# Attention scores and values as split three-term products in a two-layer decoder trunk

## The chip, the cores and the metric

The kernel runs on one core of one Trainium2 chip. The metric is device time in microseconds (us) from the launch to the last output. The kernel before was timed three times: 1607.34, 1608.2 and 1609.05 us, median 1608.2 us.

## The reference

A decoder trunk of two layers over 256 positions of width 1024, in fp32. Each layer has a feed-forward block, a token mixer of three recurrent branches, cross-attention into 256 memory tokens, and a second feed-forward block; each is followed by a LayerNorm. The part that matters here is the cross-attention with 4 heads of width 256:

```
q = (x @ wq).reshape(bsz, seq, XA_HEADS, XA_HEAD_DIM)
k, v = jnp.split(mem @ wkv, 2, axis=-1)
s = jnp.einsum('bshd,bmhd->bhsm', q, k) * (XA_HEAD_DIM ** -0.5)
p = jax.nn.softmax(s, axis=-1)
o = jnp.einsum('bhsm,bmhd->bshd', p, v).reshape(bsz, seq, D_MODEL)
return o @ wo
```

Inputs, output and weights are fp32.

## The kernel before

Activations stay on the chip. Weights stream in pieces of 128 x 1024 numbers through a ring of six raw slots. For nearly every piece ScalarE (ACT) rounds it into `ring_hi` (a ring of three slots, type fp32r) and VectorE (DVE) subtracts that from the raw piece and writes the rest into `ring_lo` (L1829). TensorE (PE) then multiplies in three terms (`mm3`, L733 to L737): high by high, high by low, low by high, all of type fp32r. Activations are split in the same way: ACT copies a result out of its PSUM bank into a rounded tile, DVE subtracts that from the bank into a low tile.

Two products are not split: the scores (L1349, `qT` against `kmT`) and the values (L1365, `vm` against `attn_pT`). Their four operands are copied out of PSUM by ACT alone, as plain fp32 (`k_evac`, `v_evac`, `q_evac`, `p_evac`), and PE takes them as fp32 matmuls.

Each engine has one program, written out by hand in the order in which it runs; engines wait for one another by counting semaphores. So an instruction that waits holds up everything behind it on its engine. Four PSUM banks (0 to 3) go round among the results (`claim`, `released`); a bank may be taken again when the semaphore that `released` names has counted its reader. In a layer the stretch of interest runs, on PE, as follows: the memory is turned; the keys in four chunks of two pieces each ("k0" to "k3", pieces a and b); value chunk v0; the RWKV output projection ("rw0", "rw1"); v1; the mixer's output projection; v2; LayerNorm 1 beside v3; the queries q0 to q3, with the scores of heads 0 and 1 between q1, q2 and q3; then, after q3:

```
turn_p(0)  scores(2)  turn_p(1)  values(0)  scores(3)
project(0, 0)  turn_p(2)  values(1)  project(0, 1)  turn_p(3)  values(2) ...
```

`turn_p` transposes a head's softmax weights into a bank; `project` is a piece of the output projection ("wo0a", "wo0b", "wo1a", ...) and first waits for the low half of a head's output (`o_evac`, L2497).

DVE's program in the same stretch is mainly `lo_to` (low halves of weight pieces, in order, up to the piece named), with the RWKV normalisation of the token mixer (L2434 to L2459, two reciprocals of 128 x 512 among it), the merge of the branches, LayerNorm 1, the score maxima (L2481, L2482) and the normalisation of the softmax weights (`normalise`, L2487, L2489). After LayerNorm 1 GpSimd (POOL) scales the token copy of x in four steps of 128 x 1024 (L2567, L2568), while the queries are multiplied.

Of the kernel before, what the change touches and what calls it, by code (L numbers as in the profile page):

```python
# [24 lines left out]
P = 128  # L25
D = 1024
# [139 lines left out]
def trunk(nc, io, consts, out):  # L166
    with ExitStack() as ctx:
# [78 lines left out]
        merged = view(reg_a, 2048, ND, T)  # L246
        BK = view(reg_a, 4096, NW, NC, 2, C)
        attn_p = view(reg_a, 0, XH, NT, M)
        attn_pT = view(reg_a, 2048, XH, 2, T)
        oT = [rounded("oT_hi", a_at, 4096, ND, T), rounded("oT_lo", w_at, 8192, ND, T)]  # L250

        cosT = view(reg_r, 0, NS, H)
# [6 lines left out]
        BKtok = view(reg_r, 4096, NQ, P)  # L259
        SV = view(reg_r, 6144, NC, 8, C)  # L260
        memT = [rounded("memT_hi", r_at, 0, ND, M), rounded("memT_lo", r_at, 2048, ND, M)]
        kmT = view(reg_r, 4096, ND, M)
        vm = view(reg_r, 6144, 2, D)

        zu = view(reg_z, 0, NW, T)
        zu2 = view(reg_z, 0, NW, H, 2)
# [40 lines left out]
        bt_tmp = [view(work, 8192 + 256 * i, NS, 16) for i in range(2)]  # L307
        c_tmp = [view(work, 8704 + 512 * i, NS, 32) for i in range(2)]
        xf = view(work, 6144, ND, T)
        qT = view(work, 4096, ND, T)  # L310
        yrw_r = [rounded("rwkv_y_hi", w_at, 6144, NW, T), rounded("rwkv_y_lo", w_at, 4096, NW, T)]
        merged_r = [rounded("merged_hi", w_at, 5120, ND, T), rounded("merged_lo", w_at, 7168, ND, T)]

# [184 lines left out]
        s_kv = sem("memory_kv_evac", 8)  # L498
        s_memT = sem("memory_turned", 4)
        s_memTe = sem("memory_turned_evac", 4)  # L500
        s_q = sem("q_evac", 4)
# [5 lines left out]
        s_pTe = sem("p_turned_evac", 4)  # L507
# [8 lines left out]
        def released(item, b):  # L516
            kind, j = item
            if kind in WIDE:
                return s_sum, sum_count(kind, j, b)
            if kind == "rowsT":  # L520
                return s_pcol, 1
            if kind == "cT":
                return s_bce, b + 1
            if kind == "bT":
                return s_bce, 2 + b + 1
            if kind == "k0":
                return s_bce, 7
# [12 lines left out]
            if kind == "lru":  # L540
                return s_m, 4 + 2 * j + b + 1
            if kind == "rw":
                return s_m, 8 + 2 * j + b + 1
            if kind == "k":
                return s_kv, j + 1
            if kind == "v":
                return s_kv, 4 + j + 1
            if kind == "q":
                return s_q, j + 1
            if kind == "attn":  # L550
                return s_oe, j + 1
            raise KeyError(kind)
# [159 lines left out]
        def _(pe):  # L712
# [248 lines left out]
            for l in range(L):  # L961
# [378 lines left out]
                memory_values(3)  # L1340

                def scores(h):
                    pe.wait_ge(*at(s_q, h + 1))
                    if h == 0:
                        pe.wait_ge(*at(s_kv, 8))
                    o = claim("attn", h)
                    for t in range(NT):
                        for d in range(2):
                            last = mm(o[:, t * M:(t + 1) * M], qT[:, 2 * h + d, t * P:(t + 1) * P],  # L1349
                                      kmT[:, 2 * h + d, :], start=(d == 0), stop=(d == 1))  # L1350
                    last.then_inc(s_sc, 1)

                def turn_p(h):
# [5 lines left out]
                    last.then_inc(s_pT, 1)  # L1359

                def values(h):
                    pe.wait_ge(*at(s_pTe, h + 1))
                    for d in range(2):
                        for m in range(2):
                            last = mm(banks[rota("attn", h)][:, d * T:(d + 1) * T], vm[:, m, (2 * h + d) * P:(2 * h + d + 1) * P],  # L1365
                                      attn_pT[:, h, m, :], start=(m == 0), stop=(m == 1))
                    last.then_inc(s_o, 1)

                first_chunk("q", 0, 1)
# [36 lines left out]
        def _(act):  # L1406
# [88 lines left out]
            for l in range(L):  # L1495
# [198 lines left out]

                def k_evac(j):
                    done_chunk(act, "k", j)
                    st.mark(f(kmT[:, 2 * j:2 * j + 2, :], bank(rota("k", j), 2, M), ACT.Copy), s_kv)

                def v_evac(j):
                    done_chunk(act, "v", j)  # L1700
                    st.mark(f(vm[:, :, 256 * j:256 * j + 256], bank(rota("v", j), 2, 256), ACT.Copy), s_kv)

                def merged_hi(j):

# [49 lines left out]

                def q_evac(j):
                    done_chunk(act, "q", j)
                    st.mark(f(qT[:, 2 * j:2 * j + 2, :], bank(rota("q", j), 2, T), ACT.Copy), s_q)

                def p_evac(h):
                    act.wait_ge(*at(s_pT, h + 1))  # L1760
                    st.mark(f(attn_pT[:, h, :, :], bank(rota("attn", h), 2, T), ACT.Copy), s_pTe)

                def o_hi(h):
                    act.wait_ge(*at(s_o, h + 1))
# [50 lines left out]
        def _(dve):  # L1815
# [325 lines left out]
            for l in range(L):  # L2141
# [279 lines left out]
                def mem_lo(b):  # L2421
# [2 lines left out]
                    st.mark(tt(memT[1][:, sl, :], bank(rota("memT", 0, b), 2, M), memT[0][:, sl, :], ALU.subtract),  # L2424
                            s_memTl)

                for b in range(4):
                    if b == 1:
                        lo_to("k", 0, 0)
                    mem_lo(b)  # L2430
# [8 lines left out]
                for h in range(2):  # L2439
                    st.then(v.reciprocal(sd[:, 2 * h:2 * h + 2, :], sd[:, 2 * h:2 * h + 2, :]))  # L2440
                    lo_to("k", 2, h)
                st.then(tt(yc, yc, sd, ALU.mult))
                for t in range(NW):
                    ins = ts(yc[:, t, :], yc[:, t, :], pc("gn_g", t), pc("gn_b", t), ALU.mult, ALU.add)
# [12 lines left out]
                lo_to("v", 0, further=False)  # L2457
                dve.wait_ge(*at(s_yrwh, 1))
                st.mark(tt(yrw_r[1], wk[0], yrw_r[0], ALU.subtract), s_yrwl)  # L2459
                lo_to("rw", 1, further=False)  # L2460
                merge(8)
                merge(9)
                lo_to("v", 1, 0, further=False)
# [29 lines left out]
                def o_evac(h):  # L2493
# [179 lines left out]
```

## Time and profile before

| | us |
|---|---|
| timed runs, median (lowest to highest) | 1608.2 (1607.34 to 1609.05) |
| profiled execution, span from first to last instruction | 1606.9 |
| PE busy / DVE busy / ACT busy / POOL busy | 1578.1 / 1248.4 / 795.6 / 223.1 |
| layer 1: first key product to last output projection | 462.6 to 609.6 |
| layer 2: the same stretch | about 796.9 later |

The page gives the profiled execution's span alone; the median of the timed runs stands 1.3 us above it. A busy PE in the page is not a PE at its peak, since the ends of pipelined matmuls overlap: the pace is read from the distance between the starts of matmuls, and a wait of PE from a start that is later than this pace. An engine's row gives start, duration, the instruction and, in brackets, how long the engine had been idle and what ended that. A DVE or ACT row's duration includes a tail which the next instruction overlaps: back to back, the next one starts 0.08 to 0.10 us before the end.

### The profile page before, as it was taken

To read this page: it belongs to the slowest core of one execution; us is meant where nothing else is said; L and a number is where in the kernel's file an instruction comes from. 1 tells how busy PE (TensorE), PEld (TensorE's weight loads), DVE (VectorE), ACT (ScalarE), POOL (GpSimd) and SP (SyncE) were. 2 spreads that over 40 slices of the span, in tenths; PEclk is the share of its full clock that TensorE was granted. 3 is DMA by queue.
4 is the path that set the end of the run, shared out by engine and by line. 5 is a ranking of instruction groups with operands and counts; after the bars stand their busy time and mean duration, and the time that the engine had idled before them with its cause. 6 is when DMAs were issued, how large, how long until landed. Compare 5 with 4: busy or idle time off the path is not lost. (4 is left out here: it accounts for less than half of the span.)

```text
span 1606.9 us, 31358 instructions
## 1 busy us (share of the span) xinstructions
PE 1578.1 (98%) x13277; PEld 1419.2 (88%) x13277; DVE 1248.4 (78%) x1624; ACT 795.6 (50%) x1018; POOL 223.1 (14%) x163
## 2 busy tenths in 40 slices
PE   9999999999999999999999999999999999999997
PEld 8888899999999988888888888999999999888886
DVE  6799789798667858766688998898976778587666
ACT  4655453763454545444455555346533545454443
POOL 2024500000000302001110435000000003010101
PEclk9999999999999999999999999999999999999999
DMA  8766654433536545666676665554345465456663
GB/s 250 215 191 183 183 142 139 134 116 113 178 114 205 177 133 164 192 186 193 207 197 187 190 180 153 159 157 123 106 139 151 128 208 164 143 165 190 189 191 131
DMA packets 380915, 267.74 MB, mean 167 GB/s; under 512 B 21132, under 2 KB 361576, under 8 KB 380776
## 3 DMA queue, kind: packets, MB, share of 16 engines
q1 hardware_dynamic: 377548, 255.16, 53.5%
q10 hardware_dynamic: 3228, 10.58, 2.0%
q8 instruction: 105, 1.72, 0.4%
q14 instruction: 34, 0.28, 0.1%
HBM read 264.66 MB, written 1.05 MB: 165 GB/s over the span
## 5 line engine op out<-in xcount | busy, mean ns | idle before, releaser
L1829 DVE TENSOR_TENSOR ring_lo<-ring_raw,ring_hi 128x1024 fp32r<-128x1024 f32 x461 | 591.9, 1288 | 193.7 <-ACT ring_hi L1410 189.3
L1410 ACT ACTIVATE ring_hi<-ring_raw 128x1024 fp32r<-128x1024 f32 x472 | 497.6, 1057 | 455.3 <-PE bank L765 204.2
L762 PE MATMUL bank<-xT,ring_hi 128*128 128x512 f32 x1344 | 335.5, 391 | 0.0
L762 PEld LDWEIGHTS bank<-xT,ring_hi 128*128 128x128 f32 x1344 | 244.2, 189 | 45.5
L735 PE MATMUL bank<-xT,ring_hi 128*128 128x256 f32 x864 | 252.2, 292 | 4.0 <-DVE region_a L2293 3.6
L736 PE MATMUL bank<-xT,ring_hi 128*128 128x256 f32 x864 | 245.1, 284 | 0.0
L737 PE MATMUL bank<-xT,ring_lo 128*128 128x256 f32 x864 | 244.9, 283 | 0.0
L765 PEld LDWEIGHTS bank<-xT,ring_lo 128*128 128x128 f32 x1344 | 183.3, 190 | 13.3 <-DVE ring_lo L1829 0.3
L765 PE MATMUL bank<-xT,ring_lo 128*128 128x256 f32 x1344 | 187.5, 282 | 0.0
L735 PEld LDWEIGHTS bank<-xT,ring_hi 128*128 128x128 f32 x864 | 166.1, 192 | 10.0 <-DVE region_a L2293 3.9
L736 PEld LDWEIGHTS bank<-xT,ring_hi 128*128 128x128 f32 x864 | 166.2, 192 | 0.6 <-issue 0.5
L737 PEld LDWEIGHTS bank<-xT,ring_lo 128*128 128x128 f32 x864 | 166.3, 192 | 0.0
L2581 POOL TENSOR_TENSOR hT_lo<-work,hT_hi 128x512 fp32r<-128x512 f32 x44 | 69.7, 1584 | 533.5 <-ACT hT_hi L1410 533.5
L735 PE MATMUL banks4to<-ring_hi,hT_hi 128*128 128x512 f32 x352 | 138.1, 392 | 1.7 <-DVE ring_lo L1829 1.7
L737 PE MATMUL banks4to<-ring_hi,hT_lo 128*128 128x512 f32 x352 | 139.6, 397 | 0.0
L736 PE MATMUL banks4to<-ring_lo,hT_hi 128*128 128x512 f32 x352 | 139.2, 396 | 0.0
L1893 DVE TENSOR_REDUCE work<-bank 128x256 f32<-128x512 f32 x176 | 116.9, 685 | 22.3 <-PE bank L765 21.5
L735 PEld LDWEIGHTS banks4to<-ring_hi,hT_hi 128*128 128x128 f32 x352 | 67.3, 191 | 16.6 <-issue 1.8
L737 PEld LDWEIGHTS banks4to<-ring_hi,hT_lo 128*128 128x128 f32 x352 | 66.1, 188 | 14.1
L736 PEld LDWEIGHTS banks4to<-ring_lo,hT_hi 128*128 128x128 f32 x352 | 66.3, 188 | 13.3
L2553 POOL TENSOR_TENSOR small<-small,constants 128x1 f32<-128x1 f32 x16 | 10.9, 683 | 482.0 <-DVE small L1850 475.1
L1410 ACT ACTIVATE work<-work 128x512 f32<-128x512 f32 (+1 forms) x52 | 35.8, 688 | 31.8 <-DVE work L1893 21.2
(353 smaller groups left out, 2514.7 us busy)
## 6 DMA issues: line engine op xcount, KB each, us to landing
ring_raw<-in_w_in_dram SPq DMA_DIRECT2D x100, 512.0 KB, 4.0
ring_raw<-in_ffn_wg_dram SPq DMA_DIRECT2D x88, 512.0 KB, 4.1
ring_raw<-in_ffn_wu_dram SPq DMA_DIRECT2D x88, 512.0 KB, 4.0
ring_raw<-in_ffn_wd_dram SPq DMA_DIRECT2D x88, 512.0 KB, 3.6
ring_raw<-in_xa_wkv_dram SPq DMA_DIRECT2D x32, 512.0 KB, 3.9
ring_raw<-in_s_glu_w_dram SPq DMA_DIRECT2D x16, 512.0 KB, 3.4
ring_raw<-in_mix_w_out_dram SPq DMA_DIRECT2D x16, 512.0 KB, 4.3
ring_raw<-in_xa_wq_dram SPq DMA_DIRECT2D x16, 512.0 KB, 4.3
```

The lines of the kernel that those rows point to most:

```text
L735: mm(o, a[0], b[0], start=first, stop=False, **kw)
L736: mm(o, a[0], b[1], start=False, stop=False, **kw)
L737: return mm(o, a[1], b[0], start=False, stop=last, **kw)
L762: mm(both, hi[:, k, :], xT_both[:, :, k, :], start=(k == 0), stop=(k == ND - 1), skip_group_check=True)
L765: last = mm(o[:, 0:T], lo[:, k, :], src[0][:, k, :], start=False, stop=(k == ND - 1), skip_group_check=True)
L1410: return nc.scalar.activation(o, i, func, **kw)
L1829: st.mark(tt(lo_flat(n), raw_flat(n), hi_flat(i), ALU.subtract), s_lo["dve"])
L1893: ins = v.tensor_reduce(o[:, m * T:(m + 1) * T], x.rearrange("p (a t) -> p t a", a=2), AX.X, ALU.add)
L2553: st.then(tt(rstd[t], vare[t], NEG_HALF, ALU.pow), s_lnr)
L2581: st.mark(tt(lo, htmp[j % 2], hi, ALU.subtract), s_hl)
```

## The change

The four operands of scores and values become pairs of a rounded and a low tile. ACT's four evacuations write the rounded tile; DVE gets sixteen new subtractions a layer (`keys_lo`, `values_lo`, `queries_lo`, `weights_lo`, four each), all from a PSUM bank and the rounded tile. PE's `scores` and `values` use `mm3`, wait for the low halves, and the banks of keys, values and queries come free with the low halves.

```
-        attn_pT = view(reg_a, 2048, XH, 2, T)
+        attn_pT = [rounded("pT_hi", a_at, 2048, XH, 2, T), rounded("pT_lo", a_at, 0, XH, 2, T)]
-        kmT = view(reg_r, 4096, ND, M)
-        vm = view(reg_r, 6144, 2, D)
+        kmT = [rounded("keys_hi", r_at, 4096, ND, M), rounded("keys_lo", z_at, 2048, ND, M)]
+        vm = [rounded("values_hi", z_at, 4624, 2, D), rounded("values_lo", z_at, 0, 2, D)]
-        qT = view(work, 4096, ND, T)
+        qT = [rounded("queries_hi", w_at, 4096, ND, T), rounded("queries_lo", w_at, 6144, ND, T)]
...
             if kind == "k":
-                return s_kv, j + 1
+                return s_kvl, j + 1
...
                 def scores(h):
-                    pe.wait_ge(*at(s_q, h + 1))
+                    pe.wait_ge(*at(s_ql, h + 1))
...
-                            last = mm(o[:, t * M:(t + 1) * M], qT[:, 2 * h + d, t * P:(t + 1) * P],
-                                      kmT[:, 2 * h + d, :], start=(d == 0), stop=(d == 1))
+                            last = mm3(o[:, t * M:(t + 1) * M], [x[:, 2 * h + d, t * P:(t + 1) * P] for x in qT],
+                                       [x[:, 2 * h + d, :] for x in kmT], d == 0, d == 1)
...
                 def values(h):
-                    pe.wait_ge(*at(s_pTe, h + 1))
+                    pe.wait_ge(*at(s_pTl, h + 1))
...
+                def keys_lo(j):
+                    dve.wait_ge(*at(s_kv, j + 1))
+                    sl = slice(2 * j, 2 * j + 2)
+                    st.mark(tt(kmT[1][:, sl, :], bank(rota("k", j), 2, M), kmT[0][:, sl, :], ALU.subtract), s_kvl)
...
                 for h in range(2):
                     st.then(v.reciprocal(sd[:, 2 * h:2 * h + 2, :], sd[:, 2 * h:2 * h + 2, :]))
                     lo_to("k", 2, h)
+                    keys_lo(h)
...
                 st.mark(tt(yrw_r[1], wk[0], yrw_r[0], ALU.subtract), s_yrwl)
+                keys_lo(2)
+                lo_to("rw", 0, further=False)
+                keys_lo(3)
                 lo_to("rw", 1, further=False)
+                values_lo(0)
...
                 merged_lo(3)
+                values_lo(1)
                 lo_to("v", 2, 0, further=False)
...
                 lo_to("q", 0)
+                values_lo(2)
+                values_lo(3)
...
+                queries_lo(0)
                 lo_to("q", 2, 0)
                 score_max(0)
+                queries_lo(1)
                 lo_to("q", 3, 0)
                 score_max(1)
+                queries_lo(2)
                 lo_to("q", 3)
                 normalise(0)
                 normalise(1)
+                queries_lo(3)
                 lo_to("wo", 0, 0)
+                weights_lo(0)
                 score_max(2)
                 lo_to("wo", 0)
+                weights_lo(1)
                 normalise(2)
                 o_evac(0)
                 score_max(3)
                 normalise(3)
+                weights_lo(2)
                 lo_to("wo", 1, 0)
                 o_evac(1)
                 lo_to("wo", 1)
+                weights_lo(3)
```

Lines of the changed kernel stand a little later (L1829 becomes L1833, and so on). On DVE, in the key stage, from the first reciprocal of the RWKV normalisation to the split of its output, the order before is this; `ring_lo` rows are low halves of the weight pieces k2b, k3a, k3b, then v0a and v0b:

```order
L2440 RECIPROCAL work<-work 128x512
L1829 TENSOR_TENSOR ring_lo<-ring_raw,ring_hi 128x1024
L2440 RECIPROCAL work<-work 128x512
L1829 TENSOR_TENSOR ring_lo<-ring_raw,ring_hi 128x1024
L2442 TENSOR_TENSOR work<-work 128x1024
L2444 TENSOR_SCALAR work<-work,param_columns 128x256 x2
L1829 TENSOR_TENSOR ring_lo<-ring_raw,ring_hi 128x1024
L2444 TENSOR_SCALAR work<-work,param_columns 128x256 x2
L2448 TENSOR_TENSOR work<-work 128x1024
L1829 TENSOR_TENSOR ring_lo<-ring_raw,ring_hi 128x1024 x2
L2450 TENSOR_TENSOR work<-work 128x1024
L2459 TENSOR_TENSOR rwkv_y_lo<-work,rwkv_y_hi 128x1024
```

The first rows of the same place in the changed kernel:

```order
L2454 RECIPROCAL work<-work 128x512
L1833 TENSOR_TENSOR ring_lo<-ring_raw,ring_hi 128x1024
L2434 TENSOR_TENSOR keys_lo<-bank,keys_hi 128x512
L2454 RECIPROCAL work<-work 128x512
L1833 TENSOR_TENSOR ring_lo<-ring_raw,ring_hi 128x1024
L2434 TENSOR_TENSOR keys_lo<-bank,keys_hi 128x512
L2457 TENSOR_TENSOR work<-work 128x1024
```

One subtraction now stands ahead of the split of k3a and a second ahead of that of k3b; a third, `keys_lo(2)`, follows the split of the RWKV output and precedes the split of rw0a, whose rows are left out here.

On DVE, after the softmax weights of heads 0 and 1 are normalised, the order before is this; the `ring_lo` rows are wo0b and wo1a, the last row is `o_evac(0)`:

```order
L1829 TENSOR_TENSOR ring_lo<-ring_raw,ring_hi 128x1024
L2481 TENSOR_REDUCE small<-bank 128x2
L2482 TENSOR_SCALAR small<-small 128x2
L1829 TENSOR_TENSOR ring_lo<-ring_raw,ring_hi 128x1024
L2487 RECIPROCAL small<-small 128x2
L2489 TENSOR_SCALAR region_a<-region_a,small 128x256 x2
L2497 TENSOR_TENSOR oT_lo<-bank,oT_hi 128x512
```

In the changed kernel the same place reads:

```order
L2524 TENSOR_TENSOR queries_lo<-bank,queries_hi 128x512
L1833 TENSOR_TENSOR ring_lo<-ring_raw,ring_hi 128x1024
L2528 TENSOR_TENSOR pT_lo<-bank,pT_hi 128x512
L2503 TENSOR_REDUCE small<-bank 128x2
L2504 TENSOR_SCALAR small<-small 128x2
L1833 TENSOR_TENSOR ring_lo<-ring_raw,ring_hi 128x1024
L2528 TENSOR_TENSOR pT_lo<-bank,pT_hi 128x512
L2509 RECIPROCAL small<-small 128x2
L2511 TENSOR_SCALAR region_a<-region_a,small 128x256 x2
L2519 TENSOR_TENSOR oT_lo<-bank,oT_hi 128x512
```

`queries_lo(3)` now stands ahead of wo0b, and `weights_lo(0)` and `weights_lo(1)` stand between wo0b and `o_evac(0)`.

## Rows read from the trace of the kernel before

**Rows 1.** Page, part 1: busy us, share of the span, instructions.
```profile
PE 1578.1 (98%) x13277; PEld 1419.2 (88%) x13277; DVE 1248.4 (78%) x1624; ACT 795.6 (50%) x1018; POOL 223.1 (14%) x163
```

**Rows 2.** Waits of PE, whole span: us in total, times, longest us.
```profile
PE bank L735 <- DVE ring_lo L1829: 0.8, 4, 0.2
```

**Rows 3.** Line L1349: engine, op, count, ns min/median/max, first and last start.
```profile
L1349 PE MATMUL bank<-region_r,work x64: 377/379/382, 560.1 to 1377.9; 128*128 128x256 f32 x64
```

**Rows 4.** Timeline, PE, after q3: start us, duration us, instruction.
```profile
577.64 1.89 PE L1365 MATMUL bank<-region_a,region_r 128*128 128x256 f32 x8
579.37 1.89 PE L1349 MATMUL bank<-region_r,work 128*128 128x256 f32 x8
581.21 0.50 PE L735 MATMUL banks4to<-ring_hi,oT_hi 128*128 128x512 f32 x1
```

**Rows 5.** Timeline, PE, three-term products of rw0.
```profile
495.54 0.28 PE L735 MATMUL bank<-rwkv_y_hi,ring_hi 128*128 128x256 f32 x1
...
495.89 0.29 PE L735 MATMUL bank<-rwkv_y_hi,ring_hi 128*128 128x256 f32 x1
```

**Rows 6.** Timeline, DVE, key stage of layer 1.
```profile
461.11 0.69 DVE L2424 TENSOR_TENSOR memT_lo<-bank,memT_hi 128x512 fp32r<-128x512 f32 x1 [6.14 <-ACT memT_hi L1410]
461.71 2.35 DVE L1829 TENSOR_TENSOR ring_lo<-ring_raw,ring_hi 128x1024 fp32r<-128x1024 f32 x2
...
481.70 1.23 DVE L1829 TENSOR_TENSOR ring_lo<-ring_raw,ring_hi 128x1024 fp32r<-128x1024 f32 x1
...
484.75 1.22 DVE L1829 TENSOR_TENSOR ring_lo<-ring_raw,ring_hi 128x1024 fp32r<-128x1024 f32 x1
...
487.91 2.36 DVE L1829 TENSOR_TENSOR ring_lo<-ring_raw,ring_hi 128x1024 fp32r<-128x1024 f32 x2
...
493.74 2.35 DVE L1829 TENSOR_TENSOR ring_lo<-ring_raw,ring_hi 128x1024 fp32r<-128x1024 f32 x2
497.43 1.23 DVE L1829 TENSOR_TENSOR ring_lo<-ring_raw,ring_hi 128x1024 fp32r<-128x1024 f32 x1 [1.34 <-ACT ring_hi L1410]
```

**Rows 7.** Timeline, PE, starts of k3a, v0a and rw0a.
```profile
483.07 0.35 PE L735 MATMUL bank<-memT_hi,ring_hi 128*128 128x256 f32 x1 [0.24 <-DVE ring_lo L1829]
...
489.28 0.36 PE L735 MATMUL bank<-ring_hi,memT_hi 128*128 128x256 f32 x1
...
495.11 0.36 PE L735 MATMUL bank<-rwkv_y_hi,ring_hi 128*128 128x256 f32 x1
```

**Rows 8.** Timeline, DVE, attention: split of wo1a, normalise(2), o_evac(0).
```profile
577.41 0.69 DVE L2481 TENSOR_REDUCE small<-bank 128x2 f32<-128x512 f32 x1 [2.66 <-PE bank L1349]
...
578.34 1.23 DVE L1829 TENSOR_TENSOR ring_lo<-ring_raw,ring_hi 128x1024 fp32r<-128x1024 f32 x1
...
579.67 0.61 DVE L2489 TENSOR_SCALAR region_a<-region_a,small 128x256 f32<-128x256 f32 x2
580.46 0.69 DVE L2497 TENSOR_TENSOR oT_lo<-bank,oT_hi 128x512 fp32r<-128x512 f32 x1 [0.17 <-ACT oT_hi L1410]
```

**Rows 9.** Timeline, ACT: q_evac(0), q_evac(3), p_evac(1).
```profile
554.54 0.59 ACT L1410 ACTIVATE work<-bank 128x512 f32<-128x512 f32 x1
...
575.24 0.60 ACT L1410 ACTIVATE work<-bank 128x512 f32<-128x512 f32 x1 [1.82 <-PE bank L737]
...
579.25 0.59 ACT L1410 ACTIVATE region_a<-bank 128x512 f32<-128x512 f32 x1
```

**Rows 10.** Timeline, POOL: scaling of x, and one weight split.
```profile
552.67 3.29 POOL L2568 TENSOR_TENSOR x_tok<-x_tok,work 128x1024 f32<-128x1024 f32 x1
556.04 3.28 POOL L2567 TENSOR_TENSOR x_tok<-x_tok,work 128x1024 f32<-128x1024 f32 x1
...
605.43 2.40 POOL L2575 TENSOR_TENSOR ring_lo<-ring_raw,ring_hi 128x1024 fp32r<-128x1024 f32 x1 [42.80 <-ACT ring_hi L1410]
```

**Rows 11.** Timeline, DVE, beside those POOL rows: split of q1b, residual sum.
```profile
554.67 2.38 DVE L1829 TENSOR_TENSOR ring_lo<-ring_raw,ring_hi 128x1024 fp32r<-128x1024 f32 x1 [0.99 <-ACT ring_hi L1410]
...
605.69 0.69 DVE L1843 SCALAR_TENSOR_TENSOR x_tok<-banks4to,x_tok 128x512 f32<-128x512 f32 x1 [1.92 <-PE banks4to L737]
```

More of the change, by code:

```diff
@@ L497, in trunk @@
         s_zz = sem("row_zeros_written", 2)
-        s_kv = sem("memory_kv_evac", 8)
+        s_kv = sem("memory_kv_hi", 8)
+        s_kvl = sem("memory_kv_lo", 8)
         s_memT = sem("memory_turned", 4)
         s_memTe = sem("memory_turned_evac", 4)
-        s_q = sem("q_evac", 4)
+        s_q = sem("q_hi", 4)
+        s_ql = sem("q_lo", 4)
         s_sc = sem("scores", 4)
@@ L506, in trunk @@
         s_pT = sem("p_turned", 4)
-        s_pTe = sem("p_turned_evac", 4)
+        s_pTe = sem("p_turned_hi", 4)
+        s_pTl = sem("p_turned_lo", 4)
         s_o = sem("o_product", 4)
@@ L544, in released @@
             if kind == "k":
-                return s_kv, j + 1
+                return s_kvl, j + 1
             if kind == "v":
-                return s_kv, 4 + j + 1
+                return s_kvl, 4 + j + 1
             if kind == "q":
-                return s_q, j + 1
+                return s_ql, j + 1
             if kind == "attn":
@@ L1342, in scores @@
                 def scores(h):
-                    pe.wait_ge(*at(s_q, h + 1))
+                    pe.wait_ge(*at(s_ql, h + 1))
                     if h == 0:
-                        pe.wait_ge(*at(s_kv, 8))
+                        pe.wait_ge(*at(s_kvl, 8))
                     o = claim("attn", h)
@@ L1361, in values @@
                 def values(h):
-                    pe.wait_ge(*at(s_pTe, h + 1))
+                    pe.wait_ge(*at(s_pTl, h + 1))
                     for d in range(2):
                         for m in range(2):
-                            last = mm(banks[rota("attn", h)][:, d * T:(d + 1) * T], vm[:, m, (2 * h + d) * P:(2 * h + d + 1) * P],
-                                      attn_pT[:, h, m, :], start=(m == 0), stop=(m == 1))
+                            last = mm3(banks[rota("attn", h)][:, d * T:(d + 1) * T],
+                                       [x[:, m, (2 * h + d) * P:(2 * h + d + 1) * P] for x in vm],
+                                       [x[:, h, m, :] for x in attn_pT], m == 0, m == 1)
                     last.then_inc(s_o, 1)
@@ L1696, in k_evac @@
                     done_chunk(act, "k", j)
-                    st.mark(f(kmT[:, 2 * j:2 * j + 2, :], bank(rota("k", j), 2, M), ACT.Copy), s_kv)
+                    st.mark(f(kmT[0][:, 2 * j:2 * j + 2, :], bank(rota("k", j), 2, M), ACT.Copy), s_kv)
                 def v_evac(j):
                     done_chunk(act, "v", j)
-                    st.mark(f(vm[:, :, 256 * j:256 * j + 256], bank(rota("v", j), 2, 256), ACT.Copy), s_kv)
+                    st.mark(f(vm[0][:, :, 256 * j:256 * j + 256], bank(rota("v", j), 2, 256), ACT.Copy), s_kv)
                 def merged_hi(j):
@@ L1756, in q_evac @@
                     done_chunk(act, "q", j)
-                    st.mark(f(qT[:, 2 * j:2 * j + 2, :], bank(rota("q", j), 2, T), ACT.Copy), s_q)
+                    st.mark(f(qT[0][:, 2 * j:2 * j + 2, :], bank(rota("q", j), 2, T), ACT.Copy), s_q)
                 def p_evac(h):
                     act.wait_ge(*at(s_pT, h + 1))
-                    st.mark(f(attn_pT[:, h, :, :], bank(rota("attn", h), 2, T), ACT.Copy), s_pTe)
+                    st.mark(f(attn_pT[0][:, h, :, :], bank(rota("attn", h), 2, T), ACT.Copy), s_pTe)
                 def o_hi(h):
@@ L2425, in mem_lo, with values_lo @@
                             s_memTl)
+                def keys_lo(j):
+                    dve.wait_ge(*at(s_kv, j + 1))
+                    sl = slice(2 * j, 2 * j + 2)
+                    st.mark(tt(kmT[1][:, sl, :], bank(rota("k", j), 2, M), kmT[0][:, sl, :], ALU.subtract), s_kvl)
+                def values_lo(j):
+                    dve.wait_ge(*at(s_kv, 4 + j + 1))
+                    sl = slice(256 * j, 256 * j + 256)
+                    st.mark(tt(vm[1][:, :, sl], bank(rota("v", j), 2, 256), vm[0][:, :, sl], ALU.subtract), s_kvl)
                 for b in range(4):
@@ L2497, in o_evac, with queries_lo, weights_lo @@
                     st.mark(tt(oT[1][:, sl, :], bank(rota("attn", h), 2, T), oT[0][:, sl, :], ALU.subtract), s_oe)
+                def queries_lo(j):
+                    dve.wait_ge(*at(s_q, j + 1))
+                    sl = slice(2 * j, 2 * j + 2)
+                    st.mark(tt(qT[1][:, sl, :], bank(rota("q", j), 2, T), qT[0][:, sl, :], ALU.subtract), s_ql)
+                def weights_lo(h):
+                    dve.wait_ge(*at(s_pTe, h + 1))
+                    st.mark(tt(attn_pT[1][:, h], bank(rota("attn", h), 2, T), attn_pT[0][:, h], ALU.subtract), s_pTl)
+                queries_lo(0)
                 lo_to("q", 2, 0)
                 score_max(0)
+                queries_lo(1)
                 lo_to("q", 3, 0)
                 score_max(1)
+                queries_lo(2)
                 lo_to("q", 3)
```

## The prediction

> **What bounds the kernel now.** I read the busy times first: PE is busy for 98% of the span, DVE for 78% [rows 1]. Then the list of what PE waits for: DVE's low halves of weights stop it four times, 0.8 us in all [rows 2]. So PE's pace sets the time almost everywhere, and at a few places DVE is just late. Last I read the timelines of the stretch that the change touches, looking for two things: how far apart matmuls start there, and where a low half of DVE ends just when PE wants it. The second layer repeats the first, 796.9 us later, so I work out one layer and double it.
>
> **What PE gains.** A group of scores or values is 4 unsplit products of 256 columns a head. The trace has 64 records for the 32 score products of both layers [rows 3], so each is run as two. Back to back, eight records take 579.37 - 577.64 = 1.73 us [rows 4]. The changed group is 12 products of fp32r, 256 columns, both operands made on the chip; the RWKV output projection has the same form, and there three take 495.89 - 495.54 = 0.35 us [rows 5], so with 0.12 each the group takes 1.44 us. The gain is 0.29 us a group, 8 groups a layer: 2.3 us a layer, 4.6 us in all.
>
> The Trainium skill (FP8 and Floating Point Precision, TensorE Precision Notes) counts a true fp32 product as four passes, all pairs of high and low. By that count three terms would cost three quarters, 1.73 x 3/4 = 1.30 us a group, a gain of 0.43 and not 0.29. The rows here give five sixths, 1.44 of 1.73, and by them I go.
>
> **What DVE gets, and where PE is waiting for it.** Sixteen subtractions a layer of a bank and a rounded tile, 128 x 512. The trace has this form: the memory's low half at 461.11, with the next instruction starting 0.60 us later [rows 6]. So one costs 0.60 us in a row of work and 0.69 us where its result is waited for.
>
> Key stage. DVE works without a gap from the reciprocals to the RWKV output, and PE is level with it. The low half of k3a ends at 481.70 + 1.23 = 482.93 [rows 6]; PE starts k3a at 483.07, after idling 0.24 us for it [rows 7]. That of k3b ends at 485.97; PE's own pace (24 products of 0.12, 0.07 for the start) brings it there at 486.02. That of v0a ends at 489.13, and PE starts v0a at 489.28. That of rw0a ends at 493.74 + 1.22 = 494.96, and PE starts rw0a at 495.11, where its pace (48 products from 489.28) would bring it too. Between end and start lie 0.15 us each time: PE is waiting at three of these and exactly level at one. `keys_lo(0)` stands ahead of k3a (+0.60), `keys_lo(1)` ahead of k3b and v0a (+1.20), `keys_lo(2)` ahead of rw0a (+1.80). The keys they subtract from were evacuated long before, so they wait for nothing; ACT's rounding of the RWKV output waits for DVE and moves with it. Nothing behind gives this back, since PE has no wait for anything that stays in place: LayerNorm 1 starts from PE's last product. Cost: 1.8 us a layer. Bounds: 1.2 if one of the three found cover, 2.1 if each cost its full 0.69.
>
> Attention, up to q3. Two score groups lie between the query chunks, and their low halves are early: PE reaches the end of q3 2 x 0.29 earlier, at 574.46 instead of 575.04.
>
> Values of head 0. Behind q3, PE has turn_p(0) (0.44), scores(2) (1.44) and turn_p(1) (0.44), and could start values(0) at 576.78. It now waits for `weights_lo(0)`. DVE's order puts `queries_lo(3)` and the wo0b split ahead of that, and `queries_lo(3)` cannot start before q3 is done and copied: ACT starts 0.20 after PE's end and takes 0.60 (575.24 against 575.04 [rows 9]); 0.05 to DVE; 0.60; 1.14 for wo0b; 0.69; 0.15 to PE. 574.46 + 3.43 = 577.89. PE waits 1.1 us.
>
> Output projection of head 0. PE has values(0) and scores(3), 2.88 us, and could project at 580.77. `o_evac(0)` stands behind more: the maximum of head 2 starts at 577.66, and p_evac(1) ends 2.43 us after that start as before (577.41 to 579.25 + 0.59 [rows 8, 9]), at 580.09; the wo1a split fits ahead of that; `weights_lo(1)` then 0.05 + 0.60; normalise(2) 0.80 (from 0.08 before the end of the split at 578.34 + 1.23, to 579.67 + 0.61); `o_evac(0)` 0.05 + 0.69; 0.06 to PE (581.15 to 581.21 [rows 4, 8]). That is 582.34, where it was 581.21: PE waits 1.6 us and is now 1.1 us late. values(1) to values(3) give back 3 x 0.29 = 0.87, since their low halves come while PE projects for 2.8 us. Attention ends 0.3 us later a layer: 2.3 gained, 2.6 waited (the 0.1 us wait before the projection was there already). Bounds: 2.3 earlier if both waits were covered, 0.9 later if PE's and DVE's hand-overs each took 0.1 us more at the six steps.
>
> At no cost: `keys_lo(3)` and `values_lo(0)` stand by a 1.34 us idle of DVE [rows 6]; `values_lo(1)`, `queries_lo(1)` and `(2)`, `weights_lo(2)` and `(3)` stand where DVE waits for ACT, which waits for PE to free a weight slot. With that cover gone each costs 0.60.
>
> `values_lo(2)`, `values_lo(3)` and `queries_lo(0)` come while POOL scales x, and here the trace shows a queue: the split of q1b takes 2.38 us instead of 1.23, ending 1.09 after POOL's step of 552.67 to 555.96, and POOL's next step starts at 556.04 [rows 10, 11]. A residual sum that reads one bank and one tile beside a POOL step (605.43 to 607.83) keeps its 0.69 us [rows 10, 11], so the new subtractions should not queue. They do delay q1b's issue: q_evac(0) ends at 554.54 + 0.59 = 555.13 [rows 9], `queries_lo(0)` then runs to 555.89, q1b is issued at 555.80. That is still before POOL's step ends at 555.96, so q1b ends at 557.05 as before, and PE wants it at 557.2. The margin is 0.16 us.
>
> **Sum.** 2 x (1.8 + 0.3) = 4.2 us on the profiled span of 1606.9, which stands 1.3 under the median: 1608.2 + 4.2 = 1612.4 us.
>
> **Rivals.**
> - POOL goes first. If `queries_lo(0)` ends 0.16 us later than reckoned, POOL's step of 556.04 takes its turn, and q1b ends 2.3 us later (3.28 less DVE's share of 1.0). PE waits 2.1 us a layer: 1612.4 + 4.2 = 1616.6. For it: the thin margin, the same in both layers. Against it: q1b only has to be in the queue. The Trainium skill (SBUF — State Buffer, Who interferes with whom) has this as a rule: a DVE instruction with two SBUF inputs and a POOL instruction that reads SBUF exclude each other for a whole instruction, the first to issue goes first, and one with a single SBUF input does not contend. The rows of q1b and of the residual sum agree; by the rule the issue order alone decides between 1612.4 and 1616.6.
> - The waits of attention are covered: PE's queue or ACT hand over sooner than I add up, or DVE reaches `weights_lo(0)` first. Then attention is 2.4 us a layer shorter, the key stage 1.8 longer: 1607.0, no change. For it: the sum has many small steps. Against it: `queries_lo(3)` hangs on the end of q3 by program order.
> - Faster: the products dominate. The 4.6 us are gained and the key stage hides most of its subtractions; it decides from the point where PE loses under 0.7 us a layer in all: 1608.2 - 4.6 - 0.2 + 0 to 1.4 = 1603.4 to 1604.8. Against it stand three starts of PE that follow an end of DVE by 0.15 us.
> - Three terms cost three quarters (the count of passes above): 0.14 more a group, of which the five groups not followed by a wait keep theirs: 1.4 us, 1611.0.
>
> **Chances.** A measurement of this kernel tells a change from none from about 0.2%, 3.2 us. Forecast 0.58 (own range 1611.5 to 1614.0), POOL first 0.14: both slower. Waits covered 0.14, three quarters 0.07: no change. Faster 0.07. So faster 0.07, same 0.21, slower 0.72. The range of 8 in 10 goes from the covered waits, 1607.0, to POOL's case with its own spread, 1617.5.
>
> **What would show it.** In the changed profile: groups of 12 at 1.44 us; k3a, k3b, v0a and rw0a of PE starting 0.15 us after DVE's low halves, with 0.8 to 0.9 us of idle named for k3a; a wait of about 1.1 us ahead of values(0) named for the low softmax weights, and about 1.6 us ahead of the first projection named for the low output; q1b still ending 1.09 after POOL's second step. Wrong would be: idle time missing at k3b and rw0a, values(0) starting right behind turn_p(1), or q1b ending behind POOL's third step.

## The result and the profile after

The changed kernel takes 1613.85 us, median of 7 runs (1610.96 to 1614.67), beside 1608.2 us of the kernel before in 7 runs (1606.77 to 1610.96). The ratio is 1.0031, 95% interval 1.0022 to 1.0040: slower by 5.0 us, 3.5 to 6.4. The forecast was 1612.4. The profiled execution has a span of 1612.5 us, where before had 1606.9.

Part 1 of the changed kernel's page, to be read beside [rows 1]:

```profile
PE 1575.6 (98%) x13341; PEld 1420.4 (88%) x13341; DVE 1264.3 (78%) x1656; ACT 795.6 (49%) x1018; POOL 223.0 (14%) x163
```

PE has 64 more matmul records (64 fp32 products, two records each, became 192) and is busy 2.5 us less; DVE has 32 more instructions. PE is busy less and the span is longer, so PE waits more. What it waits for, over the whole span of the changed kernel (us in total, times, longest us):

```profile
PE bank L738 <- DVE ring_lo L1833: 3.8, 8, 0.8
PE banks4to L738 <- DVE oT_lo L2519: 2.8, 2, 1.4
PE bank L738 <- DVE pT_lo L2528: 1.8, 2, 0.9
```

The first line was 0.8 us in four waits [rows 2]; the other two are new. Each is at the place that the prediction named. The timeline of PE in the key stage of layer 1, starts of k3a, k3b, v0a and rw0a:

```profile
485.36 0.36 PE L738 MATMUL bank<-memT_hi,ring_hi 128*128 128x256 f32 x1 [0.84 <-DVE ring_lo L1833]
488.91 0.39 PE L738 MATMUL bank<-memT_hi,ring_hi 128*128 128x256 f32 x1 [0.44 <-DVE ring_lo L1833]
492.16 0.36 PE L738 MATMUL bank<-ring_hi,memT_hi 128*128 128x256 f32 x1
498.59 0.36 PE L738 MATMUL bank<-rwkv_y_hi,ring_hi 128*128 128x256 f32 x1 [0.44 <-DVE ring_lo L1833]
```

And DVE there:

```profile
480.01 0.69 DVE L2434 TENSOR_TENSOR keys_lo<-bank,keys_hi 128x512 fp32r<-128x512 f32 x1
...
483.99 1.23 DVE L1833 TENSOR_TENSOR ring_lo<-ring_raw,ring_hi 128x1024 fp32r<-128x1024 f32 x1
485.13 0.68 DVE L2434 TENSOR_TENSOR keys_lo<-bank,keys_hi 128x512 fp32r<-128x512 f32 x1
...
487.63 1.22 DVE L1833 TENSOR_TENSOR ring_lo<-ring_raw,ring_hi 128x1024 fp32r<-128x1024 f32 x1
...
495.49 1.23 DVE L2474 TENSOR_TENSOR rwkv_y_lo<-work,rwkv_y_hi 128x1024 fp32r<-128x1024 f32 x1 [1.20 <-ACT rwkv_y_hi L1414]
496.63 0.68 DVE L2434 TENSOR_TENSOR keys_lo<-bank,keys_hi 128x512 fp32r<-128x512 f32 x1
497.23 2.35 DVE L1833 TENSOR_TENSOR ring_lo<-ring_raw,ring_hi 128x1024 fp32r<-128x1024 f32 x2
```

The split of k3a ends at 483.99 + 1.23 = 485.22, and PE starts k3a 0.14 us later, as it did before [rows 6, 7]. k3b starts closer behind its split, 0.06 us after 487.63 + 1.22 = 488.85. A `keys_lo` moves what follows by 0.60 us (496.63 to 497.23). The 0.84 us of idle at k3a are the 0.24 of before plus 0.60. Just ahead of the split of the RWKV output DVE is idle for 1.20 us, waiting for ACT. The kernel before has the same gap of 1.20 us there, ending at 492.60; the prediction does not speak of it, and the first experiment uses it.

To compare kernels I take PE's distance from the first key product of a layer to the first matmul after the last output projection (the stretch; 146.98 us before in layer 1, 147.15 in layer 2), and the same for single starts. In both layers v0a comes 1.20 later than before, rw0a 1.80 later, and turn_p(0), behind q3, 1.23 and 1.04 later; the stretch is longer by 2.03 and 1.83, together 3.9 us. The rows at both ends and at turn_p(0), layer 1, first of the kernel before:

```profile
462.61 1.52 PE L1310 MATMUL bank<-memT_hi,ring_hi 128*128 128x256 f32 x8
...
575.04 0.60 PE L1357 MATMUL bank<-constants,region_a 128*128 128x128 f32 x4
...
609.59 1.36 PE L892 MATMUL bank<-constants 128*128 128x128 f32 x11
```

and of the changed kernel, whose turn_p(0) at 577.95 stands in the next list:

```profile
464.29 1.52 PE L1313 MATMUL bank<-memT_hi,ring_hi 128*128 128x256 f32 x8
...
613.30 1.36 PE L895 MATMUL bank<-constants 128*128 128x128 f32 x11
```

PE in attention, changed kernel, layer 1: turn_p(0), scores(2), turn_p(1), values(0), and the first projection:

```profile
577.95 0.60 PE L1360 MATMUL bank<-constants,region_a 128*128 128x128 f32 x4
578.31 0.36 PE L738 MATMUL bank<-keys_hi,queries_hi 128*128 128x256 f32 x1
...
579.82 0.60 PE L1360 MATMUL bank<-constants,region_a 128*128 128x128 f32 x4
...
581.33 0.39 PE L738 MATMUL bank<-pT_hi,values_hi 128*128 128x256 f32 x1 [0.92 <-DVE pT_lo L2528]
...
582.89 0.28 PE L738 MATMUL bank<-keys_hi,queries_hi 128*128 128x256 f32 x1
...
583.97 0.28 PE L738 MATMUL bank<-keys_hi,queries_hi 128*128 128x256 f32 x1
...
585.85 0.50 PE L738 MATMUL banks4to<-ring_hi,oT_hi 128*128 128x512 f32 x1 [1.36 <-DVE oT_lo L2519]
```

And DVE, `queries_lo(3)` to `o_evac(0)`:

```profile
578.85 0.69 DVE L2524 TENSOR_TENSOR queries_lo<-bank,queries_hi 128x512 fp32r<-128x512 f32 x1 [2.11 <-ACT queries_hi L1414]
579.46 1.22 DVE L1833 TENSOR_TENSOR ring_lo<-ring_raw,ring_hi 128x1024 fp32r<-128x1024 f32 x1
580.59 0.69 DVE L2528 TENSOR_TENSOR pT_lo<-bank,pT_hi 128x512 fp32r<-128x512 f32 x1
...
583.65 0.69 DVE L2528 TENSOR_TENSOR pT_lo<-bank,pT_hi 128x512 fp32r<-128x512 f32 x1 [0.32 <-ACT pT_hi L1414]
...
585.10 0.69 DVE L2519 TENSOR_TENSOR oT_lo<-bank,oT_hi 128x512 fp32r<-128x512 f32 x1
```

DVE idles 2.11 us on `queries_lo(3)`, then splits wo0b, then does the low softmax weights for which PE is waiting.

The two stretches hold 3.9 of the 5.6 us between the two spans; 0.2 is there already ahead of 378 us. The rest is TensorE's clock, which a table by windows of the changed kernel shows (window, its us, busy PE, PEld, DVE, ACT, POOL, then the granted clock, DMA share, GB/s):

```profile
378.00:380.00 2.00, 1.93 (x11) 1.94 (x12) 1.97 (x4) 0.00 (x0) 0.00 (x0) 0.68 0.18 51
380.00:382.60 2.60, 2.60 (x15) 2.49 (x13) 1.49 (x3) 0.00 (x0) 0.00 (x0) 0.59 0.00 0
```

The kernel before at the same place, layer 1 and layer 2:

```profile
378.00:380.00 2.00, 2.00 (x17) 2.00 (x18) 2.00 (x3) 0.00 (x0) 0.00 (x0) 1.00 0.08 23
...
1174.00:1176.00 2.00, 2.00 (x13) 2.00 (x14) 2.00 (x3) 0.00 (x0) 0.00 (x0) 0.71 0.16 41
```

Full clock (2.4 GHz) reads 1.00, the lower level (1.2 GHz) 0.50. Just ahead PE has idled 1.82 us on DVE in a token mixer stage (L2297), which the change does not touch. Products of 256 columns there start 0.21 us apart and not 0.12, and about 1.5 us go. Before has this idle in both layers and the low clock behind it in layer 2 alone; the changed kernel's profile has it in both. One more such low-clock spell, 1.5 us: 3.9 + 0.2 + 1.5 = 5.6. The last section counts these spells in the other profiles and in the timed runs.

### The profile page after: what moved, and what is told of

Read it like the earlier page. It is cut to its first block and busy times, and to the rows that moved or that the text cites. A ratio compares the mean times of both kernels' runs of the same rounds, so it can differ in the third digit from the quotient of the medians.

```text
span 1612.5 us, 31518 instructions
## 1 busy us (share of the span) xinstructions
PE 1575.6 (98%) x13341; PEld 1420.4 (88%) x13341; DVE 1264.3 (78%) x1656; ACT 795.6 (49%) x1018; POOL 223.0 (14%) x163
## 5 line engine op out<-in xcount | busy, mean ns | idle before, releaser
L1833 DVE TENSOR_TENSOR ring_lo<-ring_raw,ring_hi 128x1024 fp32r<-128x1024 f32 x461 | 588.5, 1281 | 182.9 <-ACT ring_hi L1414 178.3
L2592 POOL TENSOR_TENSOR small<-small,constants 128x1 f32<-128x1 f32 x16 | 10.9, 683 | 487.3 <-DVE small L1854 480.4
```

The lines of the kernel that those rows point to most:

```text
L1833: st.mark(tt(lo_flat(n), raw_flat(n), hi_flat(i), ALU.subtract), s_lo["dve"])
L2592: st.then(tt(rstd[t], vare[t], NEG_HALF, ALU.pow), s_lnr)
```

## The experiments

All eight were timed beside the kernel before, in 11 runs each (e4 in 5, e7 in 4); the differences below are (ratio - 1) x 1608.2 us. "Stretch" is the sum over both layers against before's 294.13 us.

| kernel | stretch, us | timed, us (95% interval) | ratio (95% interval) |
|---|---|---|---|
| changed kernel | +3.9 | +5.0 (3.5 to 6.4) | 1.0031 (1.0022 to 1.0040) |
| e1 keys in the gap | +1.6 | +1.4 (0.0 to 2.9) | 1.0009 (1.0000 to 1.0018) |
| e2 values only | +0.9 | +0.2 (-1.3 to 1.6) | 1.0001 (0.9992 to 1.0010) |
| e3 scores only | +2.9 | +1.9 (0.5 to 3.4) | 1.0012 (1.0003 to 1.0021) |
| e4 keys twice | +8.2 | +7.9 (5.8 to 9.8) | 1.0049 (1.0036 to 1.0061) |
| e5 attention order | -1.3 | -1.6 (-3.1 to -0.2) | 0.9990 (0.9981 to 0.9999) |
| e6 both orders | -3.6 | -2.9 (-4.3 to -1.4) | 0.9982 (0.9973 to 0.9991) |
| e7 behind POOL | +10.3 | +10.9 (7.9 to 13.8) | 1.0068 (1.0049 to 1.0086) |
| e8 values, attention order | -2.7 | -2.6 (-3.9 to -1.1) | 0.9984 (0.9976 to 0.9993) |

In all nine the sum read from the stretch lies inside the timed interval. So this stretch is where the change acts. Of the low clock there is none inside it, but for layer 2 of e7, so the rival of the expectations by which a lower clock is the loss (C) falls for what the stretch shows. The ratios expected for e1, e2, e3, e6 and e8 lie inside the intervals.

**e1: two key subtractions in DVE's gap.** `keys_lo(1)` and `keys_lo(2)` move ahead of DVE's wait for the rounded RWKV output:

```
                     lo_to("k", 2, h)
-                    keys_lo(h)
+                    if h == 0:
+                        keys_lo(0)
...
                 lo_to("v", 0, further=False)
+                keys_lo(1)
+                keys_lo(2)
                 dve.wait_ge(*at(s_yrwh, 1))
                 st.mark(tt(yrw_r[1], wk[0], yrw_r[0], ALU.subtract), s_yrwl)
-                keys_lo(2)
```

> The changed kernel with keys_lo(1) and keys_lo(2) moved into the 1.2 us in which DVE waits for ACT's rounded copy of the RWKV output; keys_lo(0) stays. Theory A (key stage: every subtraction ahead of a weight split that PE waits for costs its 0.60 us): k3a of PE still starts late by 0.6 us, k3b, v0a and rw0a by 0.6 to 0.7 instead of 1.2, 1.2 and 1.8; 1.1 to 1.2 us a layer come back, 2.3 in all, so the ratio to the kernel before is about 1.0017 where the change alone stands at 1.0025 to 1.0031. Rival B (the keys cost nothing in the end, the loss is the hand-overs of the attention stage alone): no change against the changed kernel, 1.003. Rival C (the loss is a lower PE clock that the change brings on, as the 3.4 us at half clock at 378.7 us of the changed profile suggest): no change either, and a stretch at half clock in the same place of this profile.

DVE of e1, where the changed kernel idled 1.20 us:

```profile
492.40 1.29 DVE L2434 TENSOR_TENSOR keys_lo<-bank,keys_hi 128x512 fp32r<-128x512 f32 x2
493.61 1.22 DVE L2477 TENSOR_TENSOR rwkv_y_lo<-work,rwkv_y_hi 128x1024 fp32r<-128x1024 f32 x1
```

The two fill the gap and the split behind them starts without a wait. v0a is now 0.61 later than before and rw0a 0.64, instead of 1.20 and 1.80; the stretch is 1.2 and 1.1 us a layer shorter than the changed kernel's. The same 16 subtractions, the same products; only the place of two differs. For these two, the cost is the place and not the work.

**e2 and e3: one half of the change each.** e2 leaves the scores unsplit, e3 the values; the core of each:

```
e2:
-                            last = mm3(o[:, t * M:(t + 1) * M], [x[:, 2 * h + d, t * P:(t + 1) * P] for x in qT],
-                                       [x[:, 2 * h + d, :] for x in kmT], d == 0, d == 1)
+                            last = mm(o[:, t * M:(t + 1) * M], qT[0][:, 2 * h + d, t * P:(t + 1) * P],
+                                      kmT[0][:, 2 * h + d, :], start=(d == 0), stop=(d == 1))
e3:
-                            last = mm3(banks[rota("attn", h)][:, d * T:(d + 1) * T],
-                                       [x[:, m, (2 * h + d) * P:(2 * h + d + 1) * P] for x in vm],
-                                       [x[:, h, m, :] for x in attn_pT], m == 0, m == 1)
+                            last = mm(banks[rota("attn", h)][:, d * T:(d + 1) * T], vm[0][:, m, (2 * h + d) * P:(2 * h + d + 1) * P],
+                                      attn_pT[0][:, h, m, :], start=(m == 0), stop=(m == 1))
```

> The changed kernel with the scores unsplit again (queries and keys plain fp32, no keys_lo, no queries_lo); values and softmax weights stay split. Theory A: key stage as in the kernel before; attention gains 4 x 0.29 us a layer, values(0) waits about 0.5 us for weights_lo(0), the first projection starts 1.4 us later than before, and the stage ends 0.5 us a layer later than before: ratio 1.0006. Rival B: the hand-overs of the softmax weights are the loss, so nearly all of it stays, 1.002 to 1.003. Rival C: 1.002 to 1.003 where the half clock shows.

> The changed kernel with the values unsplit again (values and softmax weights plain fp32, no values_lo, no weights_lo); queries and keys stay split. Theory A: 1.8 us a layer lost in the key stage as in the changed kernel; attention ends 0.4 us a layer earlier than before; ratio 1.0018 (+2.9 us). Rival B: without the softmax weights' low halves there is no wait left, ratio 0.9995 or below. Rival C: 1.002 where the half clock shows.

The halves add up: 0.9 + 2.9 = 3.8 us of stretch against 3.9 for both. In e2, with no key subtractions, v0a and rw0a stand where they stood before (26.68 and 32.50 us behind the first key product). PE of e2 at values(0) and the first projection:

```profile
579.73 0.38 PE L738 MATMUL bank<-pT_hi,values_hi 128*128 128x256 f32 x1 [0.24 <-DVE pT_lo L2526]
...
584.24 0.50 PE L738 MATMUL banks4to<-ring_hi,oT_hi 128*128 128x512 f32 x1 [1.11 <-DVE oT_lo L2517]
```

Without `queries_lo(3)` ahead of it, values(0) waits 0.24 and not 0.92; the projection still waits 1.11, behind `weights_lo(1)` and normalise(2). In e3 the key stage costs its full 1.8 and the projection waits 0.74. The timed intervals of e2 and e3 overlap; the traces separate them.

**e4: keys_lo(0) to keys_lo(2) done twice.**

```
+                def again(j):
+                    dve.wait_ge(*at(s_kv, j + 1))
+                    sl = slice(2 * j, 2 * j + 2)
+                    st.then(tt(kmT[1][:, sl, :], bank(rota("k", j), 2, M), kmT[0][:, sl, :], ALU.subtract))
...
                     lo_to("k", 2, h)
+                    again(h)
                     keys_lo(h)
...
+                again(2)
                 keys_lo(2)
```

> The changed kernel with keys_lo(0), keys_lo(1) and keys_lo(2) each done twice, the first waited for. Theory A: each copy costs 0.7 us more, at the same starts of PE: k3a +0.7, k3b and v0a +1.4, rw0a +2.1 against the changed kernel, 4.2 us in all, ratio to the kernel before 1.005 to 1.0057. Rival B: the copies are hidden, 1.003. Rival C: 1.003.

PE of e4 at k3a, k3b and rw0a:

```profile
485.05 0.35 PE L738 MATMUL bank<-memT_hi,ring_hi 128*128 128x256 f32 x1 [1.56 <-DVE ring_lo L1833]
489.32 0.39 PE L738 MATMUL bank<-memT_hi,ring_hi 128*128 128x256 f32 x1 [1.17 <-DVE ring_lo L1833]
...
499.74 0.36 PE L738 MATMUL bank<-rwkv_y_hi,ring_hi 128*128 128x256 f32 x1 [1.17 <-DVE ring_lo L1833]
```

Each idle is longer than in the changed kernel by 0.72 or 0.73 us (0.84 to 1.56, twice 0.44 to 1.17), rw0a comes 2.18 later, and the end of the stretch 2.15 and 2.17. Every subtraction on this path is paid in full, and nothing behind gives it back. A copy costs 0.72 and not 0.60, since `st.then` makes DVE wait for its end before the next one. The ratio, 1.0049, stands a little under the range expected (1.005 to 1.0057), which its interval overlaps.

**e5: another order in attention, the work unchanged.** DVE splits wo0b ahead of `queries_lo(3)` and does `o_evac(0)` ahead of normalise(2) and `weights_lo(1)`; ACT copies the first turned weights ahead of a weight piece and rounds the first output sooner:

```
                 softmax_exp(1)
                 hi_to("wo", 0, 0)
                 q_evac(3)
-                hi_to("wo", 0)
                 p_evac(0)
+                hi_to("wo", 0)
                 softmax_exp(2)
-                p_evac(1)
                 o_hi(0)
+                p_evac(1)
...
-                queries_lo(3)
                 lo_to("wo", 0, 0)
+                queries_lo(3)
                 weights_lo(0)
                 score_max(2)
                 lo_to("wo", 0)
-                weights_lo(1)
-                normalise(2)
                 o_evac(0)
+                normalise(2)
+                weights_lo(1)
```

> The changed kernel with another order in the attention stage alone: DVE splits wo0b ahead of queries_lo(3), and takes o_evac(0) ahead of normalise(2) and weights_lo(1); ACT evacuates the softmax weights of head 0 ahead of rounding wo1a, and the output of head 0 ahead of the weights of head 1. Theory A: values(0) then waits 0.1 us or less, the first projection 0.2 us, so the stage gives back 2.4 us a layer, and the stretch from the first key product to the turn after the output projection takes 146.6 us instead of 149.0 (before: 147.0); ratio to the kernel before 0.9995 to 1.0005. Rival B (waits of PE are set by the products' and ACT's pace, not by this order): 148.5 us or more, ratio 1.002 to 1.003.

PE of e5 at turn_p(1), values(0) and the first projection:

```profile
577.60 0.60 PE L1360 MATMUL bank<-constants,region_a 128*128 128x128 f32 x4
577.96 0.36 PE L738 MATMUL bank<-pT_hi,values_hi 128*128 128x256 f32 x1
...
581.10 0.50 PE L738 MATMUL banks4to<-ring_hi,oT_hi 128*128 128x512 f32 x1
```

Neither start names an idle any more: the waits on `pT_lo` and `oT_lo` are gone from the list. values(0) follows turn_p(1) by 0.36 us, its pace; the projection comes 0.2 us later than its pace, as expected. The stretch is 2.6 us a layer shorter than the changed kernel's; the 1.8 of the key stage is still in it, and it is nevertheless shorter than before's. The ratio, 0.9990, is a little under the range expected, which its interval overlaps. e5 moves rows of DVE and of ACT at once, so the share of each is not shown.

**e6: the edits of e1 and e5 together. e8: those of e2 and e5 together.** No line is edited beyond those of the two.

> The two orders together: keys_lo(1) and (2) in the wait for ACT's copy, as in the first experiment, and the attention order of the one before. Theory A: 147.85 less 2.4 = 145.4 us for the stretch, 1.6 us a layer less than before, 3.2 us in all: ratio 0.998. What is left of the loss is keys_lo(0), 0.6 us a layer. Rival B: 1.001 as with the keys' move alone.

> Only values and softmax weights split (scores unsplit), with the attention order of the two kernels above. Theory A: no subtraction in the key stage, values(0) does not wait, the first projection starts 0.4 us earlier than in the kernel before, and three more groups give 0.29 each: 1.27 us a layer less than before, stretch 145.7 us, ratio 0.9984. If splitting the scores pays for its 0.6 us in the key stage, the kernel with both orders is 0.3 us a layer faster than this one.

Both beat the kernel before and the changed one. In e6 the stretch is 145.29 and 145.26 us, in e8 145.73 and 145.72: e6 is 0.44 us shorter a layer in the traces, which the timed runs (1605.59 and 1605.26 us) cannot tell. With the two orders the split products thus bring a net gain, 3.6 us in e6. The orders alone, on unsplit products, were not run; in the kernel before, PE starts values(0) at its pace and the first projection 0.1 us late, so the attention order has little to take there.

**e7: q1b issued behind POOL's third step.** `queries_lo(0)` is done twice, so that the split of q1b is issued later:

```
+                dve.wait_ge(*at(s_q, 1))
+                st.then(tt(qT[1][:, 0:2, :], bank(rota("q", 0), 2, T), qT[0][:, 0:2, :], ALU.subtract))
                 queries_lo(0)
```

> The changed kernel with queries_lo(0) done twice, the first waited for, so that the split of q1b is issued 0.72 us later, 0.45 us after POOL's third step instead of 0.27 ahead of it. Theory A (a split and a POOL step exclude each other for a whole step, and the one that is issued first goes first): q1b ends behind POOL's third step, about 2.3 us later than without the copy, PE idles 2.1 us ahead of q1b in each layer, the stretch takes 151.1 us, ratio 1.005 to 1.006. Rival (they share the port by halves, or DVE goes first whenever it asks): q1b ends about 0.7 us later, PE idles 0.5 us, ratio 1.003 to 1.0035.

First the changed kernel, POOL's second and third step of scaling x:

```profile
556.19 3.28 POOL L2607 TENSOR_TENSOR x_tok<-x_tok,work 128x1024 f32<-128x1024 f32 x1
559.55 3.28 POOL L2606 TENSOR_TENSOR x_tok<-x_tok,work 128x1024 f32<-128x1024 f32 x1
```

and DVE beside them, `values_lo(2)` and `(3)`, `queries_lo(0)`, split of q1b:

```profile
557.12 1.27 DVE L2439 TENSOR_TENSOR values_lo<-bank,values_hi 128x512 fp32r<-128x512 f32 x2
558.68 0.69 DVE L2524 TENSOR_TENSOR queries_lo<-bank,queries_hi 128x512 fp32r<-128x512 f32 x1 [0.29 <-ACT queries_hi L1414]
559.28 1.27 DVE L1833 TENSOR_TENSOR ring_lo<-ring_raw,ring_hi 128x1024 fp32r<-128x1024 f32 x1
```

The split is issued at 559.28, 0.19 us before POOL's second step ends at 559.47; it ends 1.08 us after that step, where the split in the kernel before ended 1.09 after [rows 10, 11], and the third step takes 3.28. Now e7, POOL's third step:

```profile
560.01 2.38 POOL L2608 TENSOR_TENSOR x_tok<-x_tok,work 128x1024 f32<-128x1024 f32 x1
```

DVE of e7:

```profile
559.87 0.69 DVE L2524 TENSOR_TENSOR queries_lo<-bank,queries_hi 128x512 fp32r<-128x512 f32 x1
560.48 3.00 DVE L1833 TENSOR_TENSOR ring_lo<-ring_raw,ring_hi 128x1024 fp32r<-128x1024 f32 x1
```

and PE of e7 at q1b, layer 1 and layer 2:

```profile
563.52 0.39 PE L738 MATMUL bank<-xT,ring_hi 128*128 128x256 f32 x1 [2.18 <-DVE ring_lo L1833]
...
1364.52 0.58 PE L738 MATMUL bank<-xT,ring_hi 128*128 128x256 f32 x1 [2.20 <-DVE ring_lo L1833]
```

Now POOL goes first: its step takes 2.38 us, undisturbed, the split of q1b 3.00, ending 1.09 after it, and PE idles 2.2 us. In layer 1 the stretch is 2.46 longer than in the changed kernel. In layer 2 it is 3.98 longer; the further 1.5 are the low clock, which here came behind this very idle. The ratio, 1.0068, stands above the range expected (1.005 to 1.006), which knew nothing of the low clock; the rival's 1.003 to 1.0035 lies outside the interval.

## Why the prediction was right, point by point

- **Direction and size.** The forecast and its own range (1611.5 to 1614.0) hold. The sum was 4.2 us; the stretches show 3.9, and the timed 3.5 to 6.4 contain both. That the median of 1613.85 stayed inside the range, by 0.15 us, is in part luck: three of the seven runs lie above 1614.0, and the low clock, of which the sum knew nothing, moves single runs by 1.5 us and more. Compared at the same mean granted clock, the changed kernel is 3.5 to 4.7 us longer, around the 4.2 of the sum (last section).
- **Matmul groups: right.** In steady run three products take 0.36 us (582.89 to 583.97 is 1.08 for three triples), so a group takes 1.44. PE reaches turn_p(0) with 1.80 - 1.23 = 0.57 us given back in layer 1, against 2 x 0.29 forecast; in layer 2 it is 0.76, where the kernel before itself is 0.19 later at turn_p(0) than in its layer 1. The rival by which three terms cost three quarters of an fp32 product falls: that would be 1.30 a group. The Trainium skill (FP8 and Floating Point Precision, TensorE Precision Notes) counts four passes for a true fp32 product; here four such products took 1.73 us [rows 4] where twelve fp32r products take 1.44, so the count of passes does not give the ratio of times.
- **Key stage: right to 0.01 us** at v0a (+1.20) and rw0a (+1.80), in both layers. e1 and e4 show that it is these subtractions and their place: two taken away from the path give 1.2 and 1.1 us back, three added cost 2.2. One reading was off: the 0.15 us between DVE's end and PE's start holds at k3a, v0a and rw0a, but at k3b it is 0.05 in the prediction's own numbers (485.97 to 486.02) and 0.06 in the changed kernel. The cost there is still the full 0.60 a subtraction: k3b comes 1.21 us later than before behind the first key product.
- **Attention: right in mechanism, a little too dear.** The cost behind turn_p(0) was put at +0.9 a layer (waits of 2.6 less the 1.7 still to gain); it is 2.03 - 1.23 = 0.80 and 1.83 - 1.04 = 0.79. From its pace PE could have started values(0) 0.36 to 0.43 us after 579.82 and waits 1.1 us, as forecast; the profile calls 0.92 of it idle, since the tail of the last transpose still counts as busy. The projection could have started at 583.97 + 0.36 = 584.33 and waits 1.5, against 1.6. From there to the end of the stretch 0.93 us come back, against 0.87. e5 takes both waits away and shortens the stretch by 2.6 us a layer, so the hand-overs were on the path.
- **The rival "waits are covered" falls** for the code as changed; e5 is that rival made true by another order.
- **POOL: right, with the margin forecast.** 0.19 us was left, against 0.16, and the split of q1b ended 1.08 us after POOL's second step, against 1.09. `values_lo` and `queries_lo`, which read a bank and one tile, keep their 0.6 to 0.7 us beside a running POOL step. e7 shows what lay behind the margin: 2.2 us of idle, against 2.1. The Trainium skill (SBUF — State Buffer, Who interferes with whom) says of the pair of ports that VectorE and GpSimd share that whoever issues first has it for the whole instruction; e7 agrees: POOL's third step, issued 0.47 us ahead of the split, takes its 2.38 us and the split ends 1.09 after it. The changed kernel shows besides that a waiting split gets in between two of POOL's steps that follow each other within 0.08 us.
- **Faster falls** as a result of this change, but e6 and e8 are what it described: the products dominate once the subtractions leave the path.

## What to carry to other kernels

A cheap instruction is as dear as its place: 0.6 us of VectorE cost 0.6 us of span where TensorE started 0.05 to 0.15 us after a VectorE result, and two in a gap of 1.2 us a few instructions later cost under 0.1 us. So before adding work to an engine that is only three quarters busy, list the starts of the bounding engine that follow one of its results closely, and keep the new work out from ahead of those. When a product becomes cheaper, check the hand-over in front of it: here the copy of an operand became two steps on two engines, and the waits went only when the order of both was changed (e5; each alone was not run).

## What the runs showed that was not expected

TensorE's granted clock fell for some 3.4 us to the 1.2 GHz level behind idles of 1.8 to 2.2 us, sometimes. e7 has the cleanest pair, since the same idle of 2.2 us stands in both layers; behind it, layer 1 and layer 2 (columns as above):

```profile
563.50:565.00 1.50, 1.48 (x12) 1.48 (x13) 1.50 (x1) 0.00 (x0) 1.50 (x1) 1.00 0.45 183
565.00:567.00 2.00, 2.00 (x19) 2.00 (x19) 2.00 (x2) 0.30 (x1) 0.73 (x1) 1.00 0.00 0
...
1364.50:1366.00 1.50, 1.48 (x7) 1.49 (x8) 1.50 (x1) 0.00 (x0) 1.50 (x1) 0.51 0.64 240
1366.00:1368.00 2.00, 2.00 (x11) 2.00 (x11) 2.00 (x2) 0.00 (x0) 0.70 (x1) 0.52 0.00 0
```

The 1.8 us idle on that subtraction (L2297 in the changed kernel) stands in both layers of all ten profiles, and the low clock follows it in 9 of the 20 places: once before, twice in the changed kernel, once each in e2, e3, e4 and e6, twice in e7, and not in e1, e5 and e8. Each time 1.5 us go. With that count, spans are explained to 0.6 us: e5, with none, has 1603.6, and before's 1606.9 - 1.5 - 1.3 gives 1604.1. So one profile of either kernel can differ by 3 us from the next for this alone, which is more than half of what was to be measured.

The mean granted clock of a whole run tells the count roughly: the profiles with no such spell read 0.998, with one 0.997, with two 0.996, with three (e7) 0.995. Roughly, since the clock is also low at the program's end, from 1607.5 us on in the changed kernel's profile. Every timed run of the changed kernel has this number, and so have the 54 runs of the kernel before that were timed beside the experiments. Mean spans in us, with the number of runs:

| granted clock | kernel before | changed kernel | difference |
|---|---|---|---|
| 0.998 | 1605.1 (15) | 1609.2 (1) | 4.1 |
| 0.997 | 1606.8 (32) | 1611.5 (4) | 4.7 |
| 0.996 | 1609.1 (7) | 1612.6 (2) | 3.5 |

At equal clock the difference lies around the 3.9 us of the stretches, within what so few runs can tell. By this count the changed kernel's seven runs have 1.1 spells on average and the kernel before 0.9, which is worth an estimated 0.4 us at 1.5 us each. Whether a kernel's code shifts the odds stays open: by the same rough count the averages go from 0.5 in e5 to 1.5 in e6, with 11 runs each.
